# Moving the gate row's product out of the second pass and into the quads, with a split scan, reordered ScalarE copies and quarter steps in the first pass

## The chip, the cores and the metric

One Trainium2 chip, all eight cores, one launch. Each core computes 128 of the 1024 latent tokens of the output. The time is device microseconds of the slowest core. TensorE, VectorE, ScalarE and GpSimd run their own instruction streams and meet at semaphores; SyncE (SP) issues most of the DMAs, in program order.

## The reference

One layer over `x` (1024 tokens of width 2048) with 256 context tokens, all in float32:

```python
shift, scale, gate = split(silu(c) @ ada_w + ada_b, 3)
h = rmsnorm(x, norm_g) * (1 + scale) + shift          # the context likewise, with c_ctx
u_pool, u_ssm, z = split(h @ in_w)                    # 1024, 1024, 2048 wide
pool = concat([(box_mean(u_g, w) - u_g) @ pool_w[g] for w in (2, 4, 8, 16)]) * pool_scale
y = gelu(scan_forward(u_ssm) + scan_backward(u_ssm) + d * u_ssm)   # complex diagonal, 64 groups
y1, y2 = split(y @ glu_w + glu_b)
mix = (concat([pool, y1 * sigmoid(y2)]) * silu(z)) @ out_w
return rmsnorm(x + gate * mix, final_g)
```

`gate` is one row of 2048 numbers. It is needed only at the very end, where `mix` is multiplied by it.

## The kernel before

Every core projects all 1280 tokens for the state space branch and only its own 128 tokens for `z` and the pooling branch. The work is in four stages.

**First pass** (`project(0, k)`, k = 0 to 15). The modulation needs `silu(c) @ ada_w` for shift and scale. It is read in four blocks b of sixteen chunks of 512 KB through a ring of four buffers (`ada_buf`, L343); each chunk is four small products on TensorE (L541). After a block, `ada_row` is copied out, spread over the partitions (L553) and turned into the modulation of four k-blocks; VectorE scales `y` (L1247, L1248), ScalarE makes the high part `h_hi` (L814, L815) and VectorE the low part `h_lo` (L1226, L1227). A `project` is 24 matmuls (L501 to L503, three products for each of 8 parts). In blocks 1 to 3 a whole `project` of the block before stands behind every fourth chunk.

**Second and third pass** (`project(1, k)`, `project(2, k)`). Each step needs an `h_lo` from VectorE, three of which can be alive at a time. VectorE also does the vertical sums of the pooling between them (`vertical`, L1277 to L1288), GpSimd the horizontal ones. After every step of the second pass stand two `gate_chunk`s (L526), eight products of one output row each in bank 7 of PSUM, with their own loads (`gate_w`, 32 of 512 KB). `gate_row_out` on VectorE (L1329) adds the bias ahead of the third pass, whose last part waits for it, as it uses bank 7.

**Quads** (q = 0 to 15, four groups of the state space each). TensorE: `states(q)` (L666), some units of other work, in some quads `readout` of the batch of four quads before (L712, L715), `turn_e(q+1)` (L656), in some `turn_y` (L727), `strips(q)` (L689, L693), another unit. VectorE: `slots(q)` (L1387 to L1399) reads the states from PSUM; `turn_e(q+1)` has to wait until it and ScalarE's `own_states(q)` (L934) have read them. Behind every fourth quad stands `scan`, then `readout_tables(q+1)` (L1374 to L1376), then `slots(q+1)`. ScalarE: `c_into_psum(q+1)`, `own_states(q)`, the units' outputs, `e_evict(q+1)` (L956), `keep_x(q+1)` (L963, L964), `gelu` (L970), `y_out` (L985), `strip_evict(q)` (L906), `strip_operands(q+1)`. `states(q+1)` waits for `e_evict` and `keep_x`; `strips(q)` waits for `gelu` and `y_out` where there are such.

The units are 16 of `z` (four matmuls of 512 columns, L595, 1 MB of weights each) and 8 of the pooling branch (eight of 256 columns, L605, 1 MB each), and three small ones. Their weights go through a ring of three buffers. A list of costs (`UNIT_COST`) and weights for the quads (`share`) set how many units stand ahead of `turn_e` in a quad (up to `STRIP_AT[q]`) and behind `strips` (up to `FILL_BEFORE[q+1]`); at most one is behind. In the kernel before, the quads 2, 6, 7, 9, 11, 14 and 15 have none ahead.

**End**. The output projection and the gated linear unit (L644, L633, L776), the residual and the last norm.

Of the kernel before, what the change touches and what calls it, by code (L numbers as in the profile page):

```python
# [31 lines left out]
GQ = 4  # L32
# [21 lines left out]
def hybrid_block(nc, a, out):  # L54
# [6 lines left out]
    with es:  # L61
# [69 lines left out]
        gate_w = [nc.alloc_sbuf_tensor_at(f"gate_w{s}", [128, 4, 256], f32, offset=GBUF + 4096 * s) for s in range(4)]  # L131
# [57 lines left out]
        DZ = q3("DZ", [128, 2, GQ, SH])  # L189
# [27 lines left out]
        TR = nc.alloc_sbuf_tensor_at("TR", [128, 2, GB * 2 * OC // 2], f32, offset=q6.at[0])  # L217
        assert q6.at[0] + 2048 <= GBUF
# [30 lines left out]
        UNITS = [("z", n // 4, n % 4) for n in range(KT)]  # L249
        POOL0 = KT  # L250
# [54 lines left out]
        GATE_CHUNKS = 2 * KT  # L305
# [20 lines left out]
        def _(sp):  # L326
# [26 lines left out]
            def gate_load(n):  # L353
                if n >= 4:
                    sp.wait_ge(sm("gate_used"), n - 3)
                sp.dma_start(gate_w[n % 4][:, :, :], a["ada_gate"][n // 2].rearrange("p (r x n) -> x p r n", r=4, x=2)[n % 2]) \
                    .then_inc(sm(f"gate_loaded{n % 4}"), 16)

# [13 lines left out]
            for n in range(4):  # L372
                gate_load(n)
            for k in range(KT):
# [9 lines left out]
                for n in range(2 * k + 4, 2 * k + 6):  # L384
                    if n < GATE_CHUNKS:
                        gate_load(n)


            def unit_load(u):
# [5 lines left out]
                if u in TURN:  # L395
# [8 lines left out]
                    src = {"z": lambda: a["w_z"][i, j], "pool": lambda: a["w_pool"][pool_group(i), j],  # L404
# [76 lines left out]
        def _(pe):  # L481
# [23 lines left out]
            def project(p, k):  # L505
                g = KT * p + k
                t, s = g // 2, k % 4 if p == 0 else (g - KT) % 3
                pe.wait_ge(sm("h_ready"), g + 1)
                pe.wait_ge(sm("w_lo_ready"), t + 1)
                seen = 0  # L510
                for mi, part, bank, c0, evictions in PARTS[p]:
# [3 lines left out]
                    if k == 0 and p == 2 and bank == 7:  # L515
                        pe.wait_ge(sm("gate_row_ready"), 1)
# [3 lines left out]
                mm.then_inc(sm("h_used"), 1)  # L520

            def gate_chunk(n):
                k, x = n // 2, n % 2
                pe.wait_ge(sm(f"gate_loaded{n % 4}"), 16 * (n // 4 + 1))
                for r in range(4):
                    mm = pe.matmul(ps[32 * r:32 * r + 1, 7, 256 * x:256 * (x + 1)], cs[:, k, 0:1], gate_w[n % 4][:, r, :],  # L526
                                   start=n == 0, stop=k == KT - 1, skip_group_check=True)
                mm.then_inc(sm("gate_used"), 1)


            pe.wait_ge(sm("cs_ready"), 1)
            pe.wait_ge(sm("ident_ready"), 2)
            pick = ident[:, :].rearrange("p (q c) -> p q c", q=4)[:, :, 0:2]
            for b in range(4):
                for k in range(KT):
# [19 lines left out]
                mm.then_inc(sm("mod_done"), 1)  # L555
            for k in range(12, 16):
# [17 lines left out]
            def unit(u):  # L574
# [10 lines left out]
                if kind == "z":  # L585
# [5 lines left out]
                    for kk in range(4):  # L591
# [3 lines left out]
                        mm = pe.matmul(ps[:, 7, :], h_own[:, k, :], w[:, NB * kk:NB * (kk + 1)], start=k == 0, stop=k == KT - 1)  # L595
                elif kind == "pool":
                    if i == 0 and j == 0:
                        pe.wait_ge(sm("z_evicted"), 4)
                    if j == 0:
# [74 lines left out]
            def strips(q):  # L674
                pe.wait_ge(sm("f_ready"), q + 1)
                pe.wait_ge(sm("bz_ready"), q + 1)
                pe.wait_ge(sm("dz_ready"), q + 1)
                if q > 0:
# [102 lines left out]
        def _(act):  # L781
# [103 lines left out]
            for e in range(6, NEV):  # L885
# [33 lines left out]
            def c_into_psum(q):  # L919

                act.wait_ge(sm(f"c_quad{q % 2}"), 16 * (q // 2 + 1))
                if q > 0:
                    act.wait_ge(sm("f_ready"), q)
                act.activation(ps[:, 4, 0:C1].rearrange("p (g ri h) -> p g ri h", g=GQ, ri=2), cq[:, q % 2, :, 0:2, :], ACT.Copy).then_inc(sm("c_up"), 1)
# [63 lines left out]
            def pair_out(dst, sem, units):  # L988
# [6 lines left out]
                if sem != "pds_ready":  # L995
# [4 lines left out]
                    (POOL0 + 10, lambda n: pair_out(pds[:, :], "pds_ready", n)), *((4 * c + 4, lambda n, c=c: z_out(c, n)) for c in range(4)),  # L1000
# [12 lines left out]
            strip_operands(0)  # L1013
            for q in range(NQ):
                if q + 1 < NQ:
                    c_into_psum(q + 1)
                own_states(q)
                units_out(FILL_BEFORE[q], STRIP_AT[q])
                if q + 1 < NQ:
                    e_evict(q + 1)  # L1020
                    keep_x(q + 1)
                if q % QB == 1 and q > QB:
                    gelu(q // QB - 1)
                if q % QB == 2 and q > QB:
                    y_out(q // QB - 1)
                strip_evict(q)
                if q + 2 < NQ:
# [32 lines left out]
        def _(dve):  # L1060
# [263 lines left out]
            def gate_row_out():  # L1324
                dve.wait_ge(sm("gbias_loaded"), 16)
                dve.wait_ge(sm("gate_used"), GATE_CHUNKS)
# [371 lines left out]
```

## Time and profile before

| | |
|---|---|
| median of 3 runs (lowest to highest) | 779.93 us (779.57 to 781.57) |
| the profiled execution | 778.79 us, span 777.0 us on its slowest core (core 5) |
| spans of the eight cores | 768.0 to 777.0 us |
| TensorE matmul busy | 614.2 us, 79% of the span |
| VectorE busy | 477.0 us, 61% |
| ScalarE, GpSimd busy | 245.2 us, 261.5 us |
| read from memory | 136.26 MB, 189 GB/s over the span |

Busy time is a mean over stages with different limits; the stages are read one by one below. Where two instructions follow each other on TensorE, the distance between their starts is the cost, since their ends are modelled.

### The profile page before, as it was taken

How to read it: one execution, taken by the hardware profiler on the slowest of the kernel's cores; microseconds unless marked ns; L12 is line 12 of the kernel's file. 1: busy time of each engine (PE TensorE's matmuls, PEld its weight loads, DVE VectorE, ACT ScalarE, POOL GpSimd, SP SyncE). 2: the span in 40 equal slices, each digit the busy share in tenths (PEclk: the TensorE clock that was granted, in tenths of full speed). 3: DMA queues.
4: the chain of work that ended last, by engine and by line, in shares of the span. 5: the costliest groups of instructions: out<-in, count | busy, mean ns of one | idle time of the engine just before them, and what ended most of it. 6: DMA issues, size and time to landing. Idle time of an engine off the chain costs nothing.

```text
span 777.0 us, 12624 instructions; the slowest of 8 cores (768.0 to 777.0 us)
## 1 busy us (share of the span) xinstructions
PE 614.2 (79%) x5008; PEld 408.8 (53%) x5008; DVE 477.0 (61%) x745; ACT 245.2 (32%) x506; POOL 261.5 (34%) x343
## 2 busy tenths in 40 slices
PE   1556887779679999898994984867977797799993
PEld 0011555456567776687783652545566686344441
DVE  5430939681728998799844779755957965700104
ACT  1621303030334444333313541434353254210101
POOL 1000000000013505359288998865577431000000
PEclk9985798989789999999996997776999998899998
DMA  8979595955077989431446766075949551899961
GB/s 232 332 236 311 196 299 160 292 169 220 21 196 201 291 246 278 96 103 42 130 145 165 208 161 219 25 182 157 252 122 271 147 184 38 262 310 311 324 225 54
DMA packets 98292, 151.77 MB, mean 195 GB/s; under 512 B 10805, under 2 KB 74293, under 8 KB 96313
## 3 DMA queue, kind: packets, MB, share of 16 engines
q1 hardware_dynamic: 85114, 136.03, 57.9%
q0 software_dynamic: 1728, 8.39, 3.5%
q10 hardware_dynamic: 11392, 6.56, 3.0%
q8 instruction: 39, 0.64, 0.3%
q14 instruction: 19, 0.16, 0.1%
HBM read 136.26 MB, written 10.49 MB: 189 GB/s over the span
## 4 chain that ended last, share of the span: by engine, by line
PE 54%; DVE 19%; DMA 17%; ACT 4%; SPq 3%; issue 2%; ACTq 1%; DVEq 0%
DMA ada_buf<-in_ada_mod 8%; PE ps L501 8%; PE ps L502 7%; PE ps L503 7%; PE ps L595 5%; PE ps L644 4%; DMA y<-in_xT 4%; PE ps L633 4%; PE ps L666 4%; PE ps L541 3%; DMA gate_w<-in_ada_gate 3%; PE ps L605 3%; PE ps L689 2%; PE ps L656 2%; DVE TV L1387 2%
## 5 line engine op out<-in xcount | busy, mean ns | idle before, releaser
L501 PE MATMUL ps<-h_hi,w_hi 128*128 128x512 f32 (+1 forms) x384 | 146.5, 381 | 29.3 <-DVE h_lo L1227 26.9
L502 PE MATMUL ps<-h_lo,w_hi 128*128 128x512 f32 (+1 forms) x384 | 142.6, 371 | 0.0
L503 PE MATMUL ps<-h_hi,w_lo 128*128 128x512 f32 (+1 forms) x384 | 141.6, 369 | 0.0
L501 PEld LDWEIGHTS ps<-h_hi,w_hi 128*128 128x128 f32 x384 | 76.7, 200 | 55.1 <-DVE h_lo L1227 24.2
L503 PEld LDWEIGHTS ps<-h_hi,w_lo 128*128 128x128 f32 x384 | 76.2, 198 | 12.0
L502 PEld LDWEIGHTS ps<-h_lo,w_hi 128*128 128x128 f32 x384 | 76.7, 200 | 10.9
L1227 DVE SCALAR_TENSOR_TENSOR h_lo<-y,mod,h_hi 128x1024 fp32r<-128x1024 f32 x48 | 70.5, 1470 | 0.0
L595 PE MATMUL ps<-w,h_own 128*128 128x512 f32 x128 | 64.0, 648 | 0.0
L1503 POOL DMA_DIRECT2D w_raw<-in_w_ssm x8 | 4.5, 562 | 173.6 <-PE ps L503 173.3
L541 PE MATMUL ps<-ada_buf,cs 128*2 128x256 f32 x512 | 42.3, 443 | 22.1 <-DMA ada_buf<-in_ada_mod 20.3
L1387 DVE TENSOR_TENSOR TV<-ps,WT 128x1152 f32<-128x1152 f32 x16 | 21.7, 1357 | 55.9 <-PE ps L666 55.5
L815 ACT ACTIVATE h_hi<-y,mod 128x1024 fp32r<-128x1024 f32 x48 | 54.6, 1138 | 0.0
L656 PE MATMUL ps<-ident,ET 128*128 128x128 f32 x128 | 21.5, 322 | 40.8 <-ACT Sown L934 37.9
L644 PE MATMUL ps<-w,brT 128*128 128x512 f32 x96 | 44.9, 625 | 4.7 <-ACT brT L992 4.7
L814 ACT ACTIVATE h_hi<-y,mod 128x256 fp32r<-128x256 f32 x48 | 24.3, 505 | 72.8 <-DVE y L1248 38.8
L666 PE MATMUL ps<-X,E 128*128 128x160 f32 x256 | 39.7, 310 | 7.8 <-ACT E L956 7.8
L666 PEld LDWEIGHTS ps<-X,E 128*128 128x128 f32 x256 | 38.4, 199 | 12.5 <-issue 12.3
L1395 DVE TENSOR_REDUCE sred<-TV 128x72 f32<-128x1152 f32 x32 | 41.8, 1348 | 2.3
L1219 DVE TENSOR_TENSOR w_lo<-w_raw,w_hi 128x768 fp32r<-128x768 f32 x24 | 26.5, 1105 | 27.0 <-POOLq L1510 15.7
L487 PE MATMUL ps<-sq,ones 128*32 128x320 f32 x128 | 19.5, 741 | 29.7 <-ACT sq L789 29.7
L1541 POOL TENSOR_TENSOR ET<-TG 128x512 f32<-128x512 f32 x32 | 41.2, 1286 | 2.5
L656 PEld LDWEIGHTS ps<-ident,ET 128*128 128x128 f32 x128 | 17.4, 166 | 46.8 <-issue 46.6
(249 smaller groups left out, 1051.2 us busy)
## 6 DMA issues: line engine op xcount, KB each, us to landing
ada_buf<-in_ada_mod SPq DMA_DIRECT2D x64, 512.0 KB, 6.4
gate_w<-in_ada_gate SPq DMA_DIRECT2D x32, 512.0 KB, 7.2
w<-in_w_z SPq DMA_DIRECT2D x32, 512.0 KB, 7.1
w<-in_out_w SPq DMA_DIRECT2D x32, 512.0 KB, 16.1
y<-in_xT SPq DMA_DIRECT2D x8, 1280.0 KB, 18.1
w<-in_w_pool SPq DMA_DIRECT2D x16, 512.0 KB, 8.2
w<-in_glu_w SPq DMA_DIRECT2D x16, 512.0 KB, 15.6
w_raw<-in_w_ssm SPq DMA_DIRECT2D x48, 128.0 KB, 4.7
```

Of the source, the lines that this page charges most:

```text
L501: pe.matmul(dst, wh, ah, start=start, stop=False, skip_group_check=True)
L502: pe.matmul(dst, wh, al, start=False, stop=False, skip_group_check=True)
L503: return pe.matmul(dst, wl, ah, start=False, stop=stop, skip_group_check=True)
L541: mm = pe.matmul(ps[32 * q:32 * q + 2, 7, ADA], cs[:, k, :], ada_buf[n % 4][:, q, :], start=k == 0, stop=k == KT - 1)
L595: mm = pe.matmul(ps[:, 7, :], h_own[:, k, :], w[:, NB * kk:NB * (kk + 1)], start=k == 0, stop=k == KT - 1)
L644: mm = pe.matmul(ps[:, n, :], brT[:, i, :], w[:, NB * n:NB * (n + 1)], start=i == 0, stop=False)
L656: mm = pe.transpose(ps[:, g, 128 * ri:128 * (ri + 1)], ET[q % ETR][:, ri, g, :, :].rearrange("p t h -> p (t h)"), ident[:, :])
L666: mm = pe.matmul(ps[:, g, NC * ri:NC * (ri + 1)], E[:, q % 2, g, ri, :], X[:, s, g, OC * ri:OC * ri + NC], start=True, stop=True)
L815: act.activation(h_hi[s][:, TC:], y[:, k, TC:], ACT.Identity, bias=mod[:, 1, k, 0:1]).then_inc(sm("h_hi_ready"), 1)
L1227: STT(h_lo[s][:, TC:], y[:, k, TC:], mod[:, 1, k, 0:1], hi[:, TC:], ALU.add, ALU.subtract).then_inc(sm("h_ready"), 1)
L1395: e = dve.tensor_reduce(sred[:, i, :, :].rearrange("p g s -> p (g s)"), t.rearrange("p g s c -> p (g s) c"), AX.X, ALU.add)
L1541: link(TT(ET[s][:, ri, :, :, :], t0, t1, op))
```

## The change

Five edits. The gate row is computed by sixteen units of four matmuls of 512 columns among the quads (in bank 6), one behind each `z` unit, from whole 1 MB chunks in the units' ring; `gate_row_out` moves to VectorE's work ahead of `slots(11)`. The scan's last eight instructions (`scanned`) move behind the next quad's `slots`, and `Z` gets a buffer of its own. On ScalarE `own_states` goes ahead of `c_into_psum`, `gelu` ahead of `e_evict`, `keep_x` behind `strip_evict`, and the last eviction of the third pass behind the first quad's operands. In the first pass each `project` is cut into four pieces of two parts, one behind each chunk from the fourth on; the last three pieces but one come behind chunk 15, the last behind L553. `DZ` moves, and GpSimd waits for the third pass ahead of it.

With the new list the units are (ahead of `turn_e` | behind `strips`; z, g = gate, p = pooling): q0 z g | z; q1 g z | g; q2 z g | z; q3 g z | g; q4 z g | z; q5 g z | g; q6 z g | z; q7 g | z; q8 g z g | z; q9 g z | g; q10 z g | p; q11 p | p; q12 p p | p; q13 p | p; q14 turn | mix; q15 none | turn.

```diff
-        UNITS = [("z", n // 4, n % 4) for n in range(KT)]
-        POOL0 = KT
+        UNITS = [u for n in range(KT) for u in (("z", n // 4, n % 4), ("gate", n, 0))]
+        POOL0 = 2 * KT
...
-        UNIT_COST = {"pool": 4, "pool_turn": 2, "pool_mix": 4, "z": 4.5, "branch_turn": 0}
+        UNIT_COST = {"pool": 4, "pool_turn": 2, "pool_mix": 4, "z": 4.5, "gate": 2, "branch_turn": 0}
...
-        share = np.cumsum([0] + [(1.6, 0.75, 0.75, 1)[q % QB] if q >= QB else 1 for q in range(NQ - 1)] + [0])
+        share = np.cumsum([0] + [(1.2, 0.9, 0.9, 1)[q % QB] if q >= QB else 1 for q in range(NQ - 1)] + [0])
...
+            LAG = 3
+
+            def piece(b, n):
+                project(0, 4 * (b - 1) + n // 4, 2 * (n % 4), 2 * (n % 4) + 2)
...
-                    if b > 0 and k % 4 == 3:
-                        if b == 1 and k == 3:
+                    if b > 0 and k >= LAG:
+                        if b == 1 and k == LAG:
                             pe.wait_ge(sm("rstd_evicted"), 1)
-                        project(0, 4 * (b - 1) + k // 4)
+                        piece(b, k - LAG)
+                if b > 0:
+                    for n in range(KT - LAG, KT - 1):
+                        piece(b, n)
...
+                if b > 0:
+                    piece(b, KT - 1)
...
                 project(1, k)
-                gate_chunk(2 * k)
-                gate_chunk(2 * k + 1)
...
+                elif kind == "gate":
+                    for r in range(4):
+                        if r == 2:
+                            middle(mm)
+                        mm = pe.matmul(ps[32 * r:32 * r + 1, 6, :], cs[:, i, 0:1], w[:, NB * r:NB * (r + 1)], start=i == 0, stop=i == KT - 1,
+                                       skip_group_check=True)
...
+
+            evict(NEV - 1)
             for q in range(NQ):
+                own_states(q)
                 if q + 1 < NQ:
                     c_into_psum(q + 1)
-                own_states(q)
                 units_out(FILL_BEFORE[q], STRIP_AT[q])
+                if q % QB == 1 and q > QB:
+                    gelu(q // QB - 1)
                 if q + 1 < NQ:
                     e_evict(q + 1)
-                    keep_x(q + 1)
-                if q % QB == 1 and q > QB:
-                    gelu(q // QB - 1)
                 if q % QB == 2 and q > QB:
                     y_out(q // QB - 1)
                 strip_evict(q)
+                if q + 1 < NQ:
+                    keep_x(q + 1)
...
             for q in range(NQ):
+                if q == gate_at:
+                    gate_row_out()
                 if q == pooled_at:
                     pooled_branch()
                 slots(q)
+                if q % QB == 0 and q > 0:
+                    scanned(q // QB - 1)
                 if q % QB == QB - 1:
                     scan(q // QB)
                 if q + 1 < NQ:
                     readout_tables(q + 1)
+            scanned(NBAT - 1)
```

## Rows read from the trace of the kernel before

**Rows 1.** Windows by stage: us, PE, PEld, DVE, ACT, POOL busy, clock, DMA.

```profile
77.10:194.50 117.40, 95.75 (x686) 62.97 (x686) 76.45 (x144) 26.18 (x37) 2.71 (x5) 0.90 0.67 223
228.70:313.80 85.10, 83.25 (x593) 61.04 (x593) 71.29 (x82) 37.02 (x60) 33.10 (x23) 0.97 0.84 243
313.80:408.40 94.60, 87.14 (x435) 73.72 (x432) 79.28 (x81) 28.76 (x42) 55.03 (x38) 0.96 0.38 106
420.00:656.60 236.60, 186.36 (x2441) 138.01 (x2442) 168.93 (x247) 94.49 (x274) 155.93 (x253) 0.87 0.58 164
656.60:777.00 120.40, 102.18 (x489) 47.33 (x487) 31.04 (x60) 16.18 (x33) 0.00 (x0) 0.93 0.76 240
```

**Rows 2.** Timeline of TensorE, first pass: start, us, instruction [idle before].

```profile
77.08 1.02 PE L553 MATMUL ps<-ident,ada_row 128*128 128x8 f32 x4 [1.10 <-DVE ada_row L1234]
...
116.44 0.51 PE L553 MATMUL ps<-ident,ada_row 128*128 128x8 f32 x4
...
123.50 0.79 PE L501 MATMUL ps<-h_hi,w_hi 128*128 128x512 f32 x1 [4.03 <-DVE h_lo L1227]
...
130.98 1.91 PE L541 MATMUL ps<-ada_buf,cs 128*2 128x256 f32 x32
132.82 0.50 PE L501 MATMUL ps<-h_hi,w_hi 128*128 128x512 f32 x1
...
137.89 0.61 PE L541 MATMUL ps<-ada_buf,cs 128*2 128x256 f32 x8
...
194.45 0.51 PE L553 MATMUL ps<-ident,ada_row 128*128 128x8 f32 x4
```

**Rows 3.** Timeline of TensorE, one step of the second pass.

```profile
235.84 1.04 PE L526 MATMUL ps<-gate_w,cs 128*1 128x256 f32 x16
236.81 0.50 PE L501 MATMUL ps<-h_hi,w_hi 128*128 128x512 f32 x1
...
240.82 1.04 PE L526 MATMUL ps<-gate_w,cs 128*1 128x256 f32 x16
```

**Rows 4.** Timeline of VectorE, second pass and its end.

```profile
268.25 4.82 DVE L1288 TENSOR_TENSOR pad<-y 128x256 f32<-128x256 f32 x1
...
313.96 2.79 DVE L1329 TENSOR_TENSOR gate_row<-ps,gate_row 1x512 f32<-1x512 f32 x4 [3.20 <-PE ps L526]
```

**Rows 5.** Timeline of TensorE among the quads.

```profile
445.65 2.34 PE L666 MATMUL ps<-X,E 128*128 128x160 f32 x16
451.44 1.07 PE L656 MATMUL ps<-ident,ET 128*128 128x128 f32 x8 [3.45 <-ACT Sown L934]
...
453.61 3.70 PE L595 MATMUL ps<-w,h_own 128*128 128x512 f32 x8
...
488.95 1.94 PE L656 MATMUL ps<-ident,ET 128*128 128x128 f32 x8 [14.55 <-ACT Sown L934]
```

**Rows 6.** Timeline of VectorE, end of the first scan.

```profile
476.39 1.40 DVE L1428 TENSOR_TENSOR TV<-TV,R 128x512 f32<-128x512 f32 x1
...
482.53 0.50 DVE L1374 TENSOR_TENSOR ps<-ps,pwq 128x320 f32<-128x320 f32 x1
```

**Rows 7.** Waits of TensorE, 420 to 657 us: us, times, longest.

```profile
PE ps L656 <- ACT Sown L934: 37.9, 9, 14.5
PE ps L689 <- ACT yst L970: 8.3, 3, 3.3
PE ps L689 <- ACT yT L985: 2.7, 3, 1.0
```

**Rows 8.** Groups by line, ScalarE: busy us, mean ns | idle before.

```profile
L906 ACT ACTIVATE strip<-ps 16x240 f32<-16x240 f32 x64 | 23.1, 361 | 13.2 <-PE ps L693 12.6
...
L963 ACT ACTIVATE X<-X 128x64 f32<-128x64 f32 x16 | 4.1, 259 | 0.0
```

**Rows 9.** Windows of TensorE and DMA: busy, clock, DMA share, GB/s.

```profile
430.00:476.00 46.00, 40.92 (x466) 1.00 0.69 197
680.00:720.00 40.00, 39.39 (x240) 0.96 0.98 311
```

More of the change, by code:

```diff
@@ L403, in unit_load @@
                         sp.wait_ge(sm("bz_ready"), NQ)
[L404 removed]
+                    src = {"z": lambda: a["w_z"][i, j], "gate": lambda: a["ada_gate"][i],
+                           "pool": lambda: a["w_pool"][pool_group(i), j],
                            "glu": lambda: a["glu_w"][i], "out": lambda: a["out_w"][i]}[kind]()
@@ L503, in three, with project @@
                 return pe.matmul(dst, wl, ah, start=False, stop=stop, skip_group_check=True)
-            def project(p, k):
+            def project(p, k, first=0, last=None):
                 g = KT * p + k
                 t, s = g // 2, k % 4 if p == 0 else (g - KT) % 3
-                pe.wait_ge(sm("h_ready"), g + 1)
-                pe.wait_ge(sm("w_lo_ready"), t + 1)
+                if first == 0:
+                    pe.wait_ge(sm("h_ready"), g + 1)
+                    pe.wait_ge(sm("w_lo_ready"), t + 1)
                 seen = 0
-                for mi, part, bank, c0, evictions in PARTS[p]:
+                for mi, part, bank, c0, evictions in PARTS[p][first:last]:
                     if k == 0 and evictions > seen:
@@ L519, in project @@
                     mm = three(bank, c0, cols, w, (h_hi[s][:, t0:t0 + cols], h_lo[s][:, t0:t0 + cols]), k == 0 and c0 == 0, k == KT - 1)
[L520 to L528, printed above, removed]
+                if last is None or last == len(PARTS[p]):
+                    mm.then_inc(sm("h_used"), 1)
             pe.wait_ge(sm("cs_ready"), 1)
             pe.wait_ge(sm("ident_ready"), 2)
+            LAG = 3
+            def piece(b, n):
+                project(0, 4 * (b - 1) + n // 4, 2 * (n % 4), 2 * (n % 4) + 2)
             pick = ident[:, :].rearrange("p (q c) -> p q c", q=4)[:, :, 0:2]
@@ L598, in unit @@
                         pe.wait_ge(sm("z_evicted"), 4)
+                    if i == 2 and j == 0:
+                        pe.wait_ge(sm("gate_row_ready"), 1)
                     if j == 0:
@@ L884, in _ @@
             act.wait_ge(sm("h_used"), STEPS)
-            for e in range(6, NEV):
+            for e in range(6, NEV - 1):
                 evict(e)
@@ L999, in _ @@
             OUTS = ((POOL0 + 8, lambda n: pair_out(pds[:, :], "pds_ready", n)), (POOL0 + 9, lambda n: pair_out(flat(pdT[:, :, :]), "pdT_ready", n)),
-                    (POOL0 + 10, lambda n: pair_out(pds[:, :], "pds_ready", n)), *((4 * c + 4, lambda n, c=c: z_out(c, n)) for c in range(4)),
+                    (POOL0 + 10, lambda n: pair_out(pds[:, :], "pds_ready", n)), *((8 * c + 7, lambda n, c=c: z_out(c, n)) for c in range(4)),
                     (FILL, lambda n: pair_out(flat(brT[:, 0:8, :]), "brT_ready", n)))
@@ L1325, in gate_row_out @@
                 dve.wait_ge(sm("gbias_loaded"), 16)
-                dve.wait_ge(sm("gate_used"), GATE_CHUNKS)
+                dve.wait_ge(sm("unit_used"), POOL0)
                 for n in range(4):
                     rows = slice(32 * n, 32 * n + 1)
-                    e = TT(gate_row[rows, :], ps[rows, 7, :], gate_row[rows, :], ALU.add)
+                    e = TT(gate_row[rows, :], ps[rows, 6, :], gate_row[rows, :], ALU.add)
                 e.then_inc(sm("gate_row_ready"), 1)
@@ L1337, in _ @@
                 low_h(p, k)
-                if g == 2 * KT:
-                    gate_row_out()
+                if g == KT:
                     dve.tensor_copy(pwe[0:64, :, :, :], pw[0:64, L - 1::-1, :, :])
@@ L1404, in scan @@
                 dve.wait_ge(sm("own_read"), QB * (b + 1))
-                D1, Z = (TV[:, i, GQ * NPAST * OC:GQ * NPAST * OC + GB * 2 * NL].rearrange("p (g ri c) -> p g ri c", g=GB, ri=2) for i in range(2))
+                D1 = TV[:, 0, GQ * NPAST * OC:GQ * NPAST * OC + GB * 2 * NL].rearrange("p (g ri c) -> p g ri c", g=GB, ri=2)
                 w = [W9[:, :, i, gs].rearrange("p s g -> p g s") for i in range(2)]
@@ L1425, in scan, with scanned @@
                 link(TT(D1[:, :, 1, 1:], u0[:, :, 1, :], u1[:, :, 0, :], ALU.add))
-                flat = [x.rearrange("p g ri c -> p (g ri c)") for x in (Z, D0[:, :, :, :], D1)]
+                flat = [x.rearrange("p g ri c -> p (g ri c)") for x in (Z[:, :, :, :], D0[:, :, :, :], D1)]
                 link(dve.tensor_tensor_scan(flat[0], flat[1], flat[2], 0.0, ALU.mult, ALU.add))
+            def scanned(b):
+                gs = slice(GB * b, GB * (b + 1))
+                u0, u1 = (TV[:, i, 0:GB * 2 * OC].rearrange("p (g ri c) -> p g ri c", g=GB, ri=2) for i in range(2))
                 TT(u0, Z[:, :, :, 0:OC], R[:, :, 0:1, 0:OC].broadcast_to([128, GB, 2, OC]), ALU.mult)
@@ L1449, in _ @@
             pooled_at = min(q for q in range(NQ) if FILL_BEFORE[q] >= POOL0 + 10)
+            gate_at = min(q for q in range(NQ) if FILL_BEFORE[q] >= POOL0)
+            assert STRIP_AT[gate_at] <= POOL0 + 4 or FILL_BEFORE[gate_at] <= POOL0 + 4
             for q in range(NQ):
+                if q == gate_at:
+                    gate_row_out()
                 if q == pooled_at:
```

25 lines of the change are left out of this document (8 added, 17 removed).

## The prediction

> **What bounds the kernel now.** I first read the cores, which lie within 9 us of each other, and took the slowest. Then the table by stage [rows 1], to see which engine is full where; then the timelines of TensorE and VectorE in each stage, for what each cycle waits for; then the waits of TensorE alone among the quads.
>
> In the first pass no engine is full: TensorE is busy for 95.8 of 117.4 us, and the DMAs bring 223 GB/s [rows 1] where they can bring 311 [rows 9]. The cycle from one L553 to the next is what counts: 39.4 us for block 1 and 39.0 for each of blocks 2 and 3 (194.45 - 116.44, halved) [rows 2]. In it TensorE waits from L553 to the first `h_lo` for 7.06 us, does that first project at the lower clock (7.5 us against 5.07 for the next), and after the second batch of chunks waits for loads, because all four buffers were full while a whole project ran.
>
> In the second pass TensorE and VectorE are both nearly full: 83.3 and 71.3 of 85.1 us [rows 1]. A TensorE step is 4.98 us, of which the two gate chunks are 0.97 [rows 3]. VectorE has 13.8 us free in all. The third pass is similar (87.1 and 79.3 of 94.6).
>
> Among the quads TensorE is busy for 186.4 of 236.6 us [rows 1]. It waits 37.9 us, nine times, for ScalarE's copy of the own states, which stands behind VectorE's `slots`; 8.3 us for gelu's copy and 2.7 for `yT` [rows 7]. A quad without a unit ahead of `turn_e` shows 3.45 us of it, and quad 4, behind the first scan, 14.55 [rows 5]. The granted clock is 0.87 there, the lowest of the stages shown.
>
> **The quarter steps.** They remove the load waits and the full buffers: a piece is 5.07 / 4 = 1.27 us of matmuls, and a chunk 1.84 / 4 = 0.46 [rows 2]. Each change between the two kinds of work costs something that no row isolates; I bound it by 0 and 0.3 us (under the 0.46 us that a whole chunk takes) and take 0.15, between them. A cycle then is 7.06 + 15 x (1.27 + 0.15) + 12 x 0.46 + 2.4 for the clock of the first pieces = 36.3 us, as the sixteenth piece lies in the wait behind L553. Against 39.1 that saves 2.8 us three times, 8.5 us; with 0 it would be 15, with 0.3 it would be 2. The loads of a block, some 9.2 MB in 36 us, are 255 GB/s, under the 311 of rows 9, so they hide. GpSimd's loads of `w_raw` wait for a project that now ends 1.3 us behind L553; they are needed a block later.
>
> **The gate chunks leave the second pass.** TensorE loses 16 x 0.97 = 15.5 us of work [rows 3]. VectorE can't follow so far. Of its 13.8 free us in that window [rows 1], about 4.5 stand at its start, where evictions are awaited, and stay. The rest, 9.3, includes the 3.2 us wait for the gate's last product [rows 4]; the 2.8 us of the gate row's addition go as well. So at most 12.1 us can go, and I take 10.5: a little idle time stays, since h's three buffers tie the engines together. At the low end only the gate row's wait or its addition goes, about 3 us, if VectorE and GpSimd get in each other's way more once VectorE has no gaps. The row for that is the L1288 of 4.82 us [rows 4] for 256 columns. The gain is kept through the third pass, which isn't changed; its own pooling chain moves with VectorE.
>
> The Trainium skill ("SBUF — State Buffer", section "SBUF: two separate sides") says that a VectorE operation with two inputs in SBUF and a GpSimd operation that reads SBUF share one port pair as an exclusive lock, so the later one waits out the whole of the other. By this rule the collisions are paid in whole GpSimd instructions, however dense VectorE is; the long L1288 agrees. The sum would then be 779 - 9 us for this step instead of 779 - 10.5.
>
> **The gate units enter the quads.** Four one-row products side by side of 256 columns cost 0.97 / 2 = 0.49 us; of 512 columns twice that, 0.97, so sixteen are 15.5 us again. What they cover is TensorE's waits. Before, 37.9 + 8.3 + 2.7 = 48.9 us. After, by quads: quads 2, 6 and 11, 3.45 us each before, have 0, since over 3.45 us of units now stand ahead. Quad 7 has a gate unit alone ahead, so 2.5 us stay, and quad 14 the turn of 0.95, which leaves 2.5. Quad 4: `scanned` is 482.53 - 476.39 = 6.1 us of VectorE's work [rows 6] that leaves the path to `slots(4)`; TensorE arrives 1.5 us earlier (in quad 3 a gate unit takes the place of a z unit, less one added) and has a gate unit more in the wait: 14.55 - 6.1 + 1.5 - 1.0 = 8.9. The rest of the 37.9 us, 37.9 - 14.55 - 5 x 3.45 = 6.1, lies behind the other scans (quads 8 to 12); `scanned` leaves their path too and gate units come in, and I take half of it, 3.2, with bounds of 0 and 6.1. Gelu now begins with the readout's end, beside `turn_e`: 0.8 us each time instead of 3.25, 3.25 and 1.83, 2.4 in all. `yT` stays at 2.7. New is `keep_x` behind `strip_evict`: four copies of 0.36 us and two of 0.26, overlapped [rows 8], so `states(q+1)` is ready 2.05 us behind `strips`, and a gate unit covers only 0.97. In quads 1, 3, 5 and 9 that is 1.1 us, 4.4 in all; behind a z or pooling unit of 3.5 us it costs nothing. Sum after: 2.5 + 8.9 + 2.5 + 3.2 + 2.4 + 2.7 + 4.4 = 26.6, so 22.3 us of waits go.
>
> Fewer waits of over 3 us should lift the granted clock from 0.87 to about 0.92: 186.4 x (1 - 0.87 / 0.92) = 10 us, bounded by 0 and 15. The loads: the 46 us of quads 1 to 4 ran at a share of 0.69 and 197 GB/s [rows 9]. Five more loads of 1.05 MB make 311 GB/s of it, the ceiling itself; I add 3 us, with bounds 0 and 10. The last eviction behind the operands gives 1 us at the start. Nothing is added for `gate_row_out` (2.8 us) at quad 11, hidden in VectorE's wait for `states(11)`; without that cover it costs its 2.8. `own_states` ahead of `c_into_psum` is 0 here, as the latter's readers come 3 us later. In sum 15.5 - 22.3 - 10 + 3 - 1 = -15 us, with bounds of 0 and -26.
>
> The Trainium skill ("DMA: Bandwidth & Descriptors", section "Specifications") gives about 358 GB/s as what memory yields to one core. By that figure the loads of the first quads would fit and the 3 us fall away, an estimate from that page; the trace holds 311 GB/s at a share of 0.98 [rows 9], and the sum goes by it.
>
> **The sum.** 778.8 - 8.5 - 10.5 - 15 = 744.8 us, made against this execution (span 777.0 and 1.8 around it). The median of the runs is 1.1 us above it, so I say 746 us. The end stage of 120.4 us [rows 1] isn't touched.
>
> **The rivals.**
> 1. *The early quads become bound by transfers.* For it: 311 GB/s needed, 311 to be had. Against: three units are loaded ahead, and quad 4's long wait lets loads catch up. The cost would be 10 us instead of 3, and the clock gives 6 us less: 746 + 7 + 6 = 759 us.
> 2. *VectorE is the bound of the second pass, and nothing but the gate row's wait goes.* For it: 71.3 of 85.1 us, with collisions [rows 1, 4]. 746 + 7.5 = 753.5 us.
> 3. *The quads do not fill: gate units are only added.* The change would not do what it says. For it: ahead of the quads after a scan VectorE sets the pace. Against: 3.45 us waits stand open in five quads. Then 15.5 - 6.1 for the scan and -5 for gelu: +4 instead of -15, 765 us.
> 4. *Slower than before: TensorE does the first pass at the lower clock.* Small products of two columns now break every piece. At half speed a project takes 5.07 us more; the twelve cost 61 us, 746 + 61 = 807. It decides from seven of the twelve on, as 7 x 5.07 = 35 us is a little over the 34 that the sum gains. Against it: behind the batches of chunks the projects ran at full speed at once [rows 2]. The Trainium skill ("TensorE: Matmul & The Clock Gate", section "HAM oscillation — how this bites in real kernels") says that bursts broken by waits for loads keep the engine at the lower clock; here the quarter steps shorten such waits, and the trace's second project at 5.07 us behind a batch of chunks doesn't show the loss.
>
> **How the numbers follow.** The forecast 0.66; rival 1 0.11, rival 2 0.10, rival 3 0.07, rival 4 0.03; no change, where several gains cancel, 0.03. The forecast's own terms, with their bounds, spread by some 8 us to both sides; with rivals 1 and 2 taken in and rival 3 and 4 left out, the range is 730 to 761 us. A measurement of this kernel can tell 0.3% from no change: faster 0.93, same 0.03, slower 0.04.
>
> **What would show it.** In the trace after: the distance between L553s 36 us and the waits for `ada_buf` gone; the second pass's step 4.4 us, with waits for `h_lo`, its end to the third pass 10 us earlier against its start; a gate unit of 1.0 us; the wait in quad 4 at 9 us, those for gelu's copy under 1 us each; new waits for `X` of 1 us behind gate units; the quads in 222 us at a clock of 0.92. Wrong would make it: waits for `w` ahead of units, a clock under 0.85 in the first pass, or a second pass that stays at 4.9 us a step.

## The result, and the profile after

The changed kernel takes 785.63 us (median of 18 runs, 780.07 to 807.1), the kernel before 778.88 (18 runs beside them). The ratio is 1.0063, 95% interval 1.0033 to 1.0093: slower by 0.6%. I had predicted 746 us, 730 to 761, and gave slower a chance of 0.04. Some executions of every kernel show a lower granted clock on one die and take longer: the ratios and their intervals leave them out, the medians of times do not, and two of the profiles below (no_horizontal_sums, gate_stays_taps_held) are of such executions. The profiled execution took 781.37 us; its slowest core, 2, spans 779.6 us, and the eight spans lie between 766.5 and 779.6.

Their mean is 772.1 us, just that of the kernel before (772.1), and the output projection begins at 662.1 us in the mean core where it began at 661.4. So in the mean the change gains nothing and loses nothing, and the slowest core, which is the time, lies 7.5 us above the mean instead of 4.9. To see what cancels, I cut the timeline of TensorE on every core at the same landmarks: each L542 (L553 before), the first project of the second and third pass, each start of `states(q)`, the first product of the output projection. The table has medians over the eight cores, in us. "Fixed" and "stays" are the experiments eviction_put_back and gate_stays, below.

| stage | before | after | fixed | stays |
|---|---|---|---|---|
| block 1, 2, 3 of the first pass | 39.2, 39.0, 37.3 | 36.4, 35.5, 35.1 | 36.2, 35.7, 35.6 | 37.0, 35.6, 35.0 |
| second pass | 82.9 | 84.4 | 84.3 | 83.7 |
| third pass | 95.2 | 90.0 | 89.7 | 94.9 |
| from its end to `states(1)` | 25.9 | 27.6 | 26.3 | 26.2 |
| quads 1 to 3 | 35.9 | 38.8 | 38.2 | 35.9 |
| quad 4 | 28.3 | 20.8 | 21.3 | 22.5 |
| quad 5 | 19.2 | 23.3 | 17.1 | 13.3 |
| quad 9 | 16.5 | 23.2 | 13.0 | 14.0 |
| quad 10 | 13.7 | 23.1 | 16.7 | 13.5 |
| quads 1 to 15 in all | 232.2 | 245.6 | 224.7 | 220.2 |

In means, which add up, the first pass won 9.8 us and the two passes 4.3; quads 1 to 15 lost 12.6, the stretch ahead of them 2.3.

The windows by stage on core 2, cut at the same landmarks, answer to [rows 1, 9]. They show us, then PE, PEld, DVE, ACT and POOL busy, the clock, the DMA share and GB/s:

```profile
76.75:183.76 107.01, 97.40 (x679) 55.47 (x679) 76.40 (x144) 26.19 (x37) 2.69 (x5) 0.93 0.81 248
218.17:298.16 79.99, 67.41 (x336) 57.32 (x336) 75.23 (x85) 41.25 (x68) 31.70 (x22) 0.91 0.34 82
298.16:392.40 94.24, 88.25 (x431) 74.92 (x432) 77.77 (x75) 24.65 (x33) 54.99 (x38) 0.94 0.35 97
400.00:660.00 260.00, 207.53 (x2569) 131.32 (x2570) 167.34 (x251) 98.72 (x279) 158.92 (x258) 0.90 0.76 218
430.00:476.00 46.00, 38.40 (x376) 19.27 (x366) 34.29 (x47) 15.21 (x49) 30.91 (x44) 0.97 0.99 280
680.00:720.00 40.00, 40.00 (x241) 18.29 (x241) 0.00 (x0) 4.72 (x7) 0.00 (x0) 0.96 0.96 313
```

The second pass lost its gate work on TensorE, and yet its median isn't shorter: VectorE is busy for 75.2 of its 80.0 us on core 2, and for 80.4 to 80.5 of its 84 to 86 us on six of the other cores. From `states(0)` to `states(15)` TensorE is busy for 207.5 us instead of 186.4, at a clock of 0.90 instead of 0.87, in a stage of 260.0 us instead of 236.6; it begins earlier, and quad 0 is longer (see the eviction, below). And in the 46 us from 430 on, in quads 1 to 4, the DMA engines are at a share of 0.99 and move 280 GB/s, where they were at 0.69 and 197 GB/s.

The timeline of TensorE in the first pass, answering to [rows 2]:

```profile
76.75 1.02 PE L542 MATMUL ps<-ident,ada_row 128*128 128x8 f32 x4 [1.10 <-DVE ada_row L1238]
...
113.03 0.51 PE L542 MATMUL ps<-ident,ada_row 128*128 128x8 f32 x4
...
114.93 1.48 PE L527 MATMUL ps<-ada_buf,cs 128*2 128x256 f32 x24
116.57 0.61 PE L527 MATMUL ps<-ada_buf,cs 128*2 128x256 f32 x8 [0.16 <-DMA ada_buf<-in_ada_mod]
120.08 0.50 PE L489 MATMUL ps<-h_hi,w_hi 128*128 128x512 f32 x1 [2.90 <-DVE h_lo L1231]
...
147.93 0.51 PE L542 MATMUL ps<-ident,ada_row 128*128 128x8 f32 x4
```

The first block is 113.03 - 76.75 = 36.3 us, the second 147.93 - 113.03 = 34.9.

VectorE in the second pass and just behind its end (298.16 us) answers to [rows 4]. The same instruction takes very different times, and the long one lies beside one of GpSimd's (POOL):

```profile
227.92 0.48 DVE L1281 SCALAR_TENSOR_TENSOR pad<-y,rmask,v_run 128x256 f32<-128x256 f32 x1
...
230.35 2.06 DVE L1231 SCALAR_TENSOR_TENSOR h_lo<-y,mod,h_hi 128x1024 fp32r<-128x1024 f32 x1
...
299.56 4.71 DVE L1281 SCALAR_TENSOR_TENSOR pad<-y,rmask,v_run 128x256 f32<-128x256 f32 x1
304.31 0.48 DVE L1281 SCALAR_TENSOR_TENSOR v_run<-y,rmask,pad 128x256 f32<-128x256 f32 x1
...
305.34 1.28 DVE L1231 SCALAR_TENSOR_TENSOR h_lo<-y,mod,h_hi 128x1024 fp32r<-128x1024 f32 x1
...
299.43 4.56 POOL L1584 TENSOR_TENSOR pdif<-pdif,inv_bc 128x2048 f32<-128x2048 f32 x1 [0.18 <-POOL pdif L1579]
```

TensorE's waits in the quads, answering to [rows 7] (us, times, longest):

```profile
PE ps L589 <- DMA w<-in_ada_gate: 33.6, 10, 9.0
PE ps L653 <- ACT Sown L935: 8.7, 4, 2.9
PE ps L584 <- ACT ust L837: 4.0, 1, 4.0
PE ps L688 <- ACT yT L986: 2.5, 3, 0.8
```

The waits that the change meant to fill are filled: 37.9 us for `Sown` are 8.7, the 8.3 for gelu's copy are gone. In their place stand 33.6 us for the loads of the gate units themselves (23.4 to 33.6 over the cores). The timeline of TensorE shows where, and answers to [rows 5]. The L663 at 480.88 us is `states(5)`, with which quad 5 begins, and L714 is the end of the readout:

```profile
431.73 1.03 PE L589 MATMUL ps<-w,cs 128*1 128x512 f32 x4 [1.26 <-DMA w<-in_ada_gate]
432.97 1.03 PE L589 MATMUL ps<-w,cs 128*1 128x512 f32 x4 [0.22 <-DMA w<-in_ada_gate]
...
473.77 1.94 PE L653 MATMUL ps<-ident,ET 128*128 128x128 f32 x8 [2.86 <-ACT Sown L935]
...
480.88 2.34 PE L663 MATMUL ps<-X,E 128*128 128x160 f32 x16
483.14 1.04 PE L589 MATMUL ps<-w,cs 128*1 128x512 f32 x8
484.11 3.70 PE L584 MATMUL ps<-w,h_own 128*128 128x512 f32 x8
...
489.33 0.41 PE L714 MATMUL ps<-F,H 128*32 128x64 f32 x16
...
501.13 3.38 PE L589 MATMUL ps<-w,cs 128*1 128x512 f32 x8 [8.75 <-DMA w<-in_ada_gate]
...
543.24 1.87 PE L589 MATMUL ps<-w,cs 128*1 128x512 f32 x4 [4.40 <-DMA w<-in_ada_gate]
545.93 1.87 PE L589 MATMUL ps<-w,cs 128*1 128x512 f32 x4 [0.82 <-DMA w<-in_ada_gate]
...
575.33 3.58 PE L589 MATMUL ps<-w,cs 128*1 128x512 f32 x8 [9.01 <-DMA w<-in_ada_gate]
...
591.74 1.87 PE L589 MATMUL ps<-w,cs 128*1 128x512 f32 x4 [6.83 <-DMA w<-in_ada_gate]
```

Quad 4's wait of 14.55 us is 2.86. But the gate units behind the strips of quads 5 and 9 (501 and 575 us) and the one ahead of `turn_e` in quad 10 (592 us) come 7 to 9 us late. Why they do is read on SyncE's queue, which issues the loads in program order. This is its timeline:

```profile
470.95 0.33 SPq L398 DMA_DIRECT2D w<-in_w_z  x1
489.79 5.08 SPq L428 DMA_DIRECT2D Mt<-strip  x8
494.92 0.58 SPq L394 DMA_DIRECT2D w<-in_ada_gate  x1
495.54 0.44 SPq L398 DMA_DIRECT2D w<-in_ada_gate  x1
...
572.06 9.10 SPq L404 DMA_DIRECT2D dif<-pd_scr  x2
581.20 4.33 SPq L394 DMA_DIRECT2D w<-in_ada_gate  x1
```

Between 471 and 490 us it issues nothing. L428 is `lay_taps(4)`, which lays quad 4's taps (rows of its strip, for a later readout) into `Mt`. It may overwrite `Mt` only once the readout of quads 0 to 3 has read it, and that readout stands in the middle of quad 5, up to 489.7 us. Its waits (us, times, longest) are:

```profile
SPq L426 <- PE ps L714: 43.7, 3, 18.5
```

Behind it in the queue stands the load of quad 5's last unit, a gate unit behind the strips: issued at 494.9 us, and its product begins at 501.1. The same happens with `lay_taps(8)` and quad 9. In quad 10 it is the 2 MB of `dif` (L404) that were issued just ahead. The kernel before had the same stop, from 474 to 505 us, and lost nothing by it:

```profile
474.43 0.63 SPq L410 DMA_DIRECT2D w<-in_w_z  x1
504.65 4.99 SPq L440 DMA_DIRECT2D Mt<-strip  x8
509.69 0.57 SPq L406 DMA_DIRECT2D w<-in_w_z  x1
```

Ahead of that stop the ring of three is filled: it then holds the last unit of quad 4 and two more. In the kernel before quad 5 takes just two units. With three in a quad, the third is not in the ring, and its load stands behind the stop.

### The profile page after: what moved, and what is told of

Read it like the earlier page. It is cut to its first block, busy times and chain, and to the rows that moved or that the text cites. A ratio compares the mean times of both kernels' runs of the same rounds, so it can differ in the third digit from the quotient of the medians.

```text
span 779.6 us, 12371 instructions; the slowest of 8 cores (766.5 to 779.6 us)
## 1 busy us (share of the span) xinstructions
PE 625.8 (80%) x4880; PEld 393.8 (51%) x4880; DVE 479.4 (62%) x745; ACT 248.3 (32%) x508; POOL 258.5 (33%) x343
## 4 chain that ended last, share of the span: by engine, by line
PE 41%; DVE 23%; DMA 21%; SPq 6%; POOL 4%; ACT 2%; issue 2%; DVEq 0%; ACTq 0%; POOLq 0%
DMA ada_buf<-in_ada_mod 6%; DVE h_lo L1231 5%; PE ps L641 5%; DMA w<-in_ada_gate 5%; PE ps L584 4%; DMA y<-in_xT 4%; PE ps L489 4%; PE ps L630 4%; SPq L428 3%; PE ps L527 3%; PE ps L663 3%; PE ps L490 3%; PE ps L491 3%; PE ps L602 3%; DVE pad L1286 2%; DVE h_lo L1230 2%
## 5 line engine op out<-in xcount | busy, mean ns | idle before, releaser
L489 PE MATMUL ps<-h_hi,w_hi 128*128 128x512 f32 (+1 forms) x384 | 148.5, 387 | 35.8 <-DVE h_lo L1231 34.7
L491 PEld LDWEIGHTS ps<-h_hi,w_lo 128*128 128x128 f32 x384 | 76.2, 198 | 12.1
L584 PE MATMUL ps<-w,h_own 128*128 128x512 f32 x128 | 61.1, 619 | 5.8 <-ACT ust L837 4.0
L589 PE MATMUL ps<-w,cs 128*1 128x512 f32 x128 | 32.0, 699 | 33.6 <-DMA w<-in_ada_gate 33.6
L527 PE MATMUL ps<-ada_buf,cs 128*2 128x256 f32 x512 | 46.1, 452 | 13.3 <-DMA ada_buf<-in_ada_mod 12.6
L663 PEld LDWEIGHTS ps<-X,E 128*128 128x128 f32 x256 | 38.3, 200 | 10.7 <-issue 9.6
L475 PE MATMUL ps<-sq,ones 128*32 128x320 f32 x128 | 19.5, 740 | 28.8 <-ACT sq L788 28.8
L663 PE MATMUL ps<-X,E 128*128 128x160 f32 x256 | 40.3, 313 | 2.3 <-ACT E L957 2.3
L584 PEld LDWEIGHTS ps<-w,h_own 128*128 128x128 f32 x128 | 23.7, 197 | 35.7 <-issue 29.5
L935 ACT ACTIVATE Sown<-ps 64x128 f32<-64x128 f32 x32 | 8.7, 272 | 99.9 <-DVEq L1392 99.7
```

The lines of the kernel that those rows point to most:

```text
L489: pe.matmul(dst, wh, ah, start=start, stop=False, skip_group_check=True)
L491: return pe.matmul(dst, wl, ah, start=False, stop=stop, skip_group_check=True)
L527: mm = pe.matmul(ps[32 * q:32 * q + 2, 7, ADA], cs[:, k, :], ada_buf[n % 4][:, q, :], start=k == 0, stop=k == KT - 1)
L589: mm = pe.matmul(ps[32 * r:32 * r + 1, 6, :], cs[:, i, 0:1], w[:, NB * r:NB * (r + 1)], start=i == 0, stop=i == KT - 1, skip_group_check=True)
L663: mm = pe.matmul(ps[:, g, NC * ri:NC * (ri + 1)], E[:, q % 2, g, ri, :], X[:, s, g, OC * ri:OC * ri + NC], start=True, stop=True)
```

## The experiments

Chips differ: the kernel before took 778.9, 785.7, 788.4 and 804.3 us (medians) on the four used. So each ratio is against the kernel before on the same chip. Where ratios are wide I go by the stages, as medians over the cores of the profiled execution. There are twelve experiments.

### The first pass alone: quarters_alone

The kernel before with `piece(b, k - LAG)` for whole projects, nothing else.

```diff
-                    if b > 0 and k % 4 == 3:
-                        project(0, 4 * (b - 1) + k // 4)
+                    if b > 0 and k >= LAG:
+                        piece(b, k - LAG)
```

> The kernel before with the first pass in quarter steps and nothing else. The profiles of before and after show a block of the first pass at 39.2, 39.0 and 37.3 us before (median of eight cores) and 36.4, 35.5 and 35.1 after. Theory A (the quarter steps are a gain of their own that is kept to the end): blocks as in after, all later stages as in before, 770 us, ratio 0.987. Rival (part of the later stages' loss comes from the cores running through the first pass faster): the time is 775 us or more, with the second pass or the quads longer than in before.

Measured: 774.17 us, ratio 0.9877 (0.9795 to 0.9959). The blocks take 36.2, 35.6 and 34.3 us, all else is as before (quads 1 to 15 in 232.8 us in the mean, 232.5 before). This part does what it should.

### The second pass without the gate: gate_left_out, no_horizontal_sums

The kernel before without the gate's product, its loads and its row's addition (the gate is the bias alone); and the same without most of GpSimd's horizontal sums of the pooling (of each window's sum only the last addition is left, so the pooling branch gives another result).

```diff
                 project(1, k)
-                gate_chunk(2 * k)
-                gate_chunk(2 * k + 1)
```

```diff
-                    while 2 * d < w:
+                    while False:
```

> The kernel before with the gate row's product left out altogether (its loads, its products and the addition of the bias to it), so the output's gate is the bias alone. Theory A (VectorE and GpSimd collide more once TensorE stops holding them apart, so the second pass can't be shorter): the second pass stays at 82 to 85 us, its VectorE busy time rises from 71 to about 77 us, the third pass loses 4 to 5 us, the whole 774 us. Rival (as predicted: VectorE's free time is taken up): passes two and three together 10 to 12 us shorter, 768 us.

> The kernel with the gate product left out (second pass 80.6 us at a VectorE busy time of 75 to 79 us, third pass 93.5 us), and GpSimd's inner horizontal sums of the pooling left out as well: each window's sum is the last addition alone, so the pooling branch's output is another. VectorE's program is the same. Theory A (VectorE is the bound of the second pass because its operations wait for GpSimd's on the memory they share): VectorE's busy time in the second pass falls by 8 us or more and the pass to 70 to 75 us. Rival (VectorE's own work is the bound): busy time and pass stay within 2 us of 75 and 80.

Measured, the first: ratio 0.9953 (0.9845 to 1.006), second pass 80.6 us, third 93.5, together 3.4 less by the stage from first to last (175.1 against 178.5). The second: 776.97 us beside 788.36 of before, without an interval; second pass 75.2, third 85.8. The second pass of core 4 in either, in the columns of the windows above:

```profile
227.04:307.08 80.04, 67.01 (x337) 56.91 (x337) 74.80 (x83) 41.28 (x68) 33.08 (x23) 0.91 0.30 80
```

```profile
224.62:299.67 75.05, 65.65 (x337) 56.20 (x338) 69.53 (x85) 36.23 (x58) 19.32 (x11) 0.92 0.28 76
```

Even with the gate gone altogether the two passes give 3.4 us, as VectorE fills 74.8 of 80.0 us. Taking 13.8 us of work from GpSimd takes 5.3 us from VectorE, whose program is the same (I had expected 8 or more); over both passes it is 9.3, from 155.4 us to 146.1 (medians). So the second pass is VectorE's, and part of VectorE's busy time comes from GpSimd's work beside it.

### The loads that come late: taps_held, taps_held_dif_early, dif_early_alone

The changed kernel with the taps of quads 4, 8 and 12 issued after the next quad's first unit loads; the same with the `dif` loads behind unit 17 instead of 30; and the latter by itself.

```diff
-                if q < NQ - 1:
+                if q % QB == 1 and q > QB:
+                    lay_taps(q - 1)
+                if q < NQ - 1 and (q % QB or q == 0):
                     lay_taps(q)
```

```diff
-                if u == POOL0 - 2:
+                if u == 17:
```

> The changed kernel, with one order of SyncE's queue changed: the taps of quads 4, 8 and 12 (lay_taps) are laid behind the loads of the next quad's units instead of ahead of them. Theory A (the gate units of quads 5 and 9 wait 9 us each because their loads stand in SyncE's queue behind lay_taps(4) and lay_taps(8), which wait for the readout in the next quad): quads 5 and 9 fall from 23.3 and 23.2 us to about 14 and 14, quad 13 by 1 to 2, and the whole by 12 to 17 us, to 767 us. Rival (the memory can't bring 3 units a quad, so the loads are late whatever the order): quads 5 and 9 stay above 20 us, or the wait moves to the next units, and the time stays within 4 us of the changed kernel.

> As the one before, and the 2 MB of pooling differences are loaded behind unit 17, in the slack of quad 4, instead of behind unit 30, where they stand ahead of the load of the last gate unit, that of quad 10. Theory A (quad 10's 23.1 us are the 7 us of those loads in front of that unit, and its low clock behind the wait): quad 10 falls to about 14 us, the whole another 6 to 9 us, to 760 us. Rival (bandwidth): the wait moves to quads 5 to 7 and nothing is gained over the one before.

> The changed kernel with the readout's weight loaded behind unit 17 instead of unit 30, the taps left as in the change. The theory, that each of the two waits is its own: quad 10 falls from 23.1 us to about 15.5, quads 5 and 9 stay at about 23 us each, quads 1 to 15 at about 238 us, the time some 8 us below the changed kernel. The rival (the loads are late because the early quads ask for more than the DMA engines give): the 2 MB only move the wait forward, quads 5 to 9 grow by about 7 us together and quads 1 to 15 stay at about 245 us.

Measured: taps_held 773.53 us, ratio 0.9885 (0.9803 to 0.9967), quad 5 in 17.5 us (23.3), quad 9 in 14.2 (23.2), quad 10 unchanged (23.6). Its 773.53 us are more than the 767 I had expected. With `dif` early too 760.61 us, ratio 0.9747 (0.9679 to 0.9815), quad 10 in 15.5. Quads 1 to 15 take 225.5 us instead of 245.6: 20 us for moving loads in a queue, with not a byte less. dif_early_alone took 810.78 us beside 804.26 of before, without an interval, and missed its expectation: quad 10 fell to 15.3 us, quads 5 and 9 stayed at 22.8 and 23.5, but quad 6 rose from 15.1 to 22.5 us. So quads 1 to 15 took 243.7 us where I had expected 238 and the rival 245. Its timeline of TensorE in quad 6 (core 4):

```profile
514.25 4.63 PE L584 MATMUL ps<-w,h_own 128*128 128x512 f32 x5 [8.82 <-DMA w<-in_w_z]
```

With the taps not held, the 2 MB are issued only behind their stop (at 494.8 us), right ahead of the loads of quad 6, which are then late. So the rival's figure came true, but bandwidth by itself isn't the reason: with the taps held, the same 2 MB behind the same unit, but issued at 481.1 us, leave quad 6 at 16.5 us. The two delays aren't each their own: here the big transfer was free only where the queue had run ahead.

### The control: before_taps_held

> The kernel before with the taps of quads 4, 8 and 12 held and nothing else. The theory: same as before within 0.3 per cent, quads 5 and 9 at 19.2 and 16.5 us as before, since no load that is needed stood behind the taps' wait there. The rival: the gain of 14 us that holding the taps gave to the changed kernel is one that the kernel before could have had too, ratio about 0.985.

Measured: 810.54 us, ratio 1.0179 (0.9875 to 1.0483), which tells nothing. The stages do: quads 5 and 9 in 19.3 and 16.5 us (19.2 and 16.5), and none of the other quads differs by more than 0.1. What is longer is the end stage, 128 us instead of 111, at a clock of 0.79 on the slowest core; the edit doesn't touch it. The stop cost the kernel before nothing.

### The eviction's new place: eviction_put_back

On the kernel with both loads mended.

```diff
-            for e in range(6, NEV - 1):
+            for e in range(6, NEV):
...
-            evict(NEV - 1)
```

> The kernel with the taps held and the differences early (760.6 us, ratio 0.9747), with the last eviction of the third pass put back ahead of the first quad's operands. There the gap from the last project to the first states (6.5 us) and quad 0 (21.1 us) are 27.6 us together, against 25.7 in the kernel before with one gate unit less. Theory A (the first z unit, in bank 7, waits for that eviction, which now stands behind GpSimd's clearing of BZ, so the edit only moves the wait): the sum falls to 26 to 27 us and the time by 0 to 2 us. Rival (the early start is a gain): the sum rises to 29 us or more and so does the time.

Measured: 760.82 us, ratio 0.9657 (0.9568 to 0.9746); from the third pass to `states(1)` 26.3 us instead of 27.4. Moved, the eviction brings `states(0)` forward (6.5 us behind the third pass instead of 11.8), but the first `z` unit then waits for it (4.0 us for `ust`, above), and quad 0 takes 21.1 us instead of 14.5. Its ratio is the lowest of all, but its interval overlaps that of taps_held_dif_early (0.9679 to 0.9815), so the 1.1 us rest on the stages.

### Scan and ScalarE's order: scan_in_one, scalar_order_as_before

Both on taps_held_dif_early: `scanned` right behind `scan`; and `own_states`, `gelu` and `keep_x` where they stood before.

```diff
-                if q % QB == 0 and q > 0:
-                    scanned(q // QB - 1)
                 if q % QB == QB - 1:
                     scan(q // QB)
+                    scanned(q // QB)
```

> The kernel with the taps held and the differences early, with the scan in one piece again. Theory A (the split gives its 6 us at quad 4 and some 4 at quads 8 and 12, once SyncE's queue no longer takes them back): quad 4 from 21.9 to 28 us, the quads 5 to 13 together 3 to 7 us longer, 770 to 773 us, ratio 0.988. Rival (what the split gives the gate units fill or the loads take): quads 4, 8 and 12 grow by less than 2 us each, 764 us or less.

> The kernel with the taps held and the differences early, with ScalarE's order inside a quad as in the kernel before (c_into_psum, own_states, e_evict, keep_x, gelu). Theory A (gelu beside turn_e gives 2.5 us in each of quads 5, 9 and 13, keep_x behind the strips costs 1 us behind a gate unit alone): quads 5, 9 and 13 are 1 to 3 us longer each, quads 1 and 3 up to 1 us shorter, 764 to 766 us. Rival (order doesn't matter, as other waits cover it): within 1 us.

Measured: 780.43 us, ratio 0.9843 (0.9581 to 1.0106), and 778.14 us, without an interval, against 788.36 before. Quads 1 to 15 took 231.4 and 232.4 us instead of 225.5. The scan's 5.9 us are mostly in quads 4 (26.3 for 21.9) and 8 (20.3 for 18.5), those of the copies' order, 6.9 us, in quads 9 (16.8 for 13.0) and 13 (19.5 for 13.5). The wait of quad 4 in scan_in_one:

```profile
478.33 1.94 PE L655 MATMUL ps<-ident,ET 128*128 128x128 f32 x8 [9.71 <-ACT Sown L937]
```

### The gate's move by itself: gate_stays, gate_stays_taps_held

The changed kernel with the gate's product back in the second pass and its loads, the list of units and the eviction as in the kernel before; and that with the taps held.

```diff
-        UNITS = [u for n in range(KT) for u in (("z", n // 4, n % 4), ("gate", n, 0))]
+        UNITS = [("z", n // 4, n % 4) for n in range(KT)]
...
                 project(1, k)
+                gate_chunk(2 * k)
+                gate_chunk(2 * k + 1)
```

> The changed kernel with the gate product put back into the second pass (four chunks of the row there, no sixteen units in the quads), everything else of the change kept but the eviction's new place: quarter steps, scan in two parts, ScalarE's new order. The theory (the gate units pay in the passes and cost more in the quads, since their loads wait behind the taps): passes two and three together about 178 us, as before (178.5), the quads 1 to 15 about 215 to 222 us (before 232.2; the scan in two parts and ScalarE's order took away 6 and 7 us where they were undone one at a time), the time about 757 to 764 us, ratio 0.965 to 0.975. The rival (the units cost nothing once the waits are gone, so moving the gate is worth its 4.5 us of the passes): quads 1 to 15 at about 225 us as in the kernels with the taps held, so the time 4 to 5 us above those, 764 to 768 us.

> The kernel above with the taps of quads 4, 8 and 12 laid after the next quad's first loads. The theory: where only two units stand in a quad, the loads are all ahead of the taps' wait already, so holding them changes nothing: within 2 us of the kernel above, quads 5 and 9 at about 17 and 13 to 16 us in both. The rival (the taps' wait costs any kernel something, by the strips' loads behind it): 3 us or more below it.

Measured: 779.32 and 783.32 us against 804.26 before on that chip, for the first a ratio of 0.9753 (0.9484 to 1.0022), too wide to rank it against eviction_put_back. By the stages, gate_stays takes 178.3 us for both passes and 220.2 for quads 1 to 15, and reaches the output projection at 641.5 us; eviction_put_back takes 174.0 and 224.7 and reaches it at 642.2. The move wins 4.3 us in the passes and loses 4.5 in the quads, even with the late loads mended. Holding the taps gives nothing (222.4), as expected of quads with fewer units.

## Why the prediction was wrong, point by point

**What bounds the kernel.** The prediction was right for the first pass and for TensorE's waits among the quads. It left out SyncE: I read the timelines of TensorE and VectorE and not the queue that feeds them, where a stop of 30 us could be seen.

**The quarter steps: right in mechanism and size.** I had 36.3 us for a cycle and -8.5 in all; measured are 36.4, 35.5 and 35.1, in means -9.8, and quarters_alone gives 1.2% by itself. The waits for `ada_buf` shrank and didn't go: 0.16 and 0.53 us in the block shown.

**The gate chunks leave the second pass: direction right, half the size.** The predicted -10.5 us were -4.5 by the stages. The failed term is "at most 12.1 us can go, and I take 10.5": it took VectorE's free time as free. In the second pass VectorE's busy time rose from 68 to 72 us to 74 to 80, with 85 instructions instead of 82. Over both passes it rose from 150.4 to 154.8 us (medians), although the gate row's addition, 2.8 us, had gone: the same work took some 7 us more. So the second pass didn't get shorter at all, and its steps are some 5.3 us instead of the 4.4 forecast; the 4.5 us came out in the third. That is rival 2, whose price of 7.5 us was 6.0. A collision is seen in the rows above: L1281 takes 4.71 us from 299.56 on, beside GpSimd's L1584 of 4.56 us from 299.43 on, and 0.48 us elsewhere. no_horizontal_sums, without part of GpSimd's work, has 75.2 us. That the collisions grew because TensorE no longer sets the pace is argued, not shown. The Trainium skill ("SBUF — State Buffer", section "SBUF: two separate sides") says that a VectorE operation with two inputs in SBUF and a GpSimd operation that reads SBUF take the shared pair of ports from each other for whole instructions. The two rows agree; the prediction had it cost 1.5 us.

**The gate units enter the quads: wrong, and the step that turned the sign.** I had -15 us; measured +12.6 in quads 1 to 15 and +2.3 ahead of them. Its terms:

- *Waits, -22.3.* The old waits went further than that (the 37.9 us for `Sown` are 8.7, gelu's 8.3 are gone). But the sum had no term for a unit whose weights are late, 33.6 us on core 2. The argument against rival 1, "three units are loaded ahead", is the step that failed: a quad uses three, and SyncE loads the third only behind `lay_taps`. The sign named for being wrong, waits for `w` ahead of units, did show. It wasn't bandwidth, rival 1's reason: taps_held_dif_early moves as many bytes and is 20 us faster there.
- *Loads, +3.* Quads 1 to 3 grew by 2.9 us, with the DMA engines at a share of 0.99; how much of it is the loads and how much the units' own work wasn't taken apart. At that share they moved 280 GB/s, not the 311 of the end stage [rows 9]. The Trainium skill ("DMA: Bandwidth & Descriptors", section "Specifications") gives about 358 GB/s per core. No stage here reaches it.
- *The units' own price, +15.5.* L589 is busy for 32.0 us. An undisturbed unit costs 0.97 us as predicted, its four products side by side (x8 in the rows, where each product counts twice; a `gate_chunk` before was four of 256 columns). But a unit's weights come in two loads, and where the second half is late the products run as two pairs, one behind the other. That takes 2.1 us at full clock (the two rows of 1.03 us from 431.73 on) and 3.7 at the lower one (the two rows of 1.87 us from 543.24 on). With the loads mended 21.5 us stay (core 2 of eviction_put_back), and TensorE's wait for `Sown` is 14.6 to 18.5 us over the cores there against 23.6 to 35.6 in gate_stays (medians 15.6 and 33.8). So 21.5 us of work, and waits for loads, fill some 18 us of waits.
- *The clock, -10.* It went from 0.87 to 0.90 on the slowest cores, where I had 0.92. What that gave back wasn't measured by itself.
- *The scan and ScalarE's order.* Both are gains, neither of the size in my sum: undoing the split costs 5.9 us where I had 6.1 for quad 4 and 3.2 more behind the other scans, and undoing the order costs 6.9 where I had 5.9 for gelu less 4.4 for `keep_x`. The waits of `states` for `X`, which those 4.4 us stood for, don't show: on core 2 `states` waits once, at `states(0)`, 2.3 us for `E`. Scan and order carry the quads' gain.
- *The last eviction, -1.* It cost 1.1 us: moved behind the operands, it is what the first `z` unit waits for. I had looked at `turn_e` and `states(0)`, not at who else needs the bank.

**The rivals.** Slower came true, by none of the mechanisms I had named. Rival 4, the first pass at the lower clock, didn't show (0.93 there, 0.90 before). Of rival 3, "only added", the runs show a mild form once the loads are mended: the gate units make the quads 4.5 us longer.

**What stays open.** Why the slowest core lies further from the mean after the change wasn't tried; quads 1 to 15 range from 241.9 to 249.2 us over the cores, and from 230.8 to 234.5 before. Quad 5 takes 13.3 us in gate_stays and 19.2 before, and which of the three edits does it wasn't taken apart. Nor did the ratios settle whether gate_stays or eviction_put_back is faster; by the stages they are equal.

## What to carry to other kernels

When work that brings its own transfers is put into an engine's idle time, walk through the queue that issues them: find its longest stop, and count the buffers against what the engine uses up until the first issue behind the stop. A stop that costs nothing now costs as soon as the ring is used up by then. And idle time of an engine whose work collides with another's isn't all to be had: here two passes shrank by 4.5 us where 12 looked free.

## What the runs showed of the hardware

- The DMA engines were at a share of 0.99 for 46 us in quads 1 to 4 and moved 280 GB/s, against 313 GB/s at 0.96 in the end stage of the same kernel.
- One VectorE instruction of 256 columns took 0.48 us at 227.92, and 4.71 us at 299.56, beside a GpSimd instruction of 4.56 us.
- Four one-row products of 512 columns side by side took 0.97 us at full clock. In two pairs, one behind the other, they took 2.1 us at full clock, and 3.38 to 3.7 us behind waits of 4 to 9 us for their load.
- A load that stood behind a stop of 18.5 us in SyncE's queue came 8.75 us late; with it issued ahead of the stop (taps_held), quad 5 took 17.5 us instead of 23.3.
